# Value stage of a decoder layer: chunk loads issued in pieces between the weight blocks

## The edit

The two DMAs of a chunk become six: four of activations (two tiles, 256 KB each) and two of gates (four tiles, 512 KB each, in rows of 512 B where there were rows of 1 KB). In the loop over the weight blocks each piece is issued at a block of its own, as soon as the tiles that used its place are made: activations ahead of blocks 6, 10, 14 and 18 of a chunk's sixteen, gates ahead of 12 and 20. Before, both loads stood together ahead of one block. VectorE's wait at the first tile of a chunk counts six landings in place of two. The first two chunks are still loaded ahead of the stage's first weight block, in twelve DMAs instead of four, and the wait for all stored activations stands at block 6 instead of block 20.

```diff
--- before.py
+++ after.py
@@ -480,15 +480,17 @@
                 first_of_stage(a[name], base)
                 rest_of_stage(a[name], base, blocks)
 
-            def load_chunk(n):
-
-                c = n % 2
-                sp.dma_start(actc[:, c].rearrange("p (i t) n -> p i (t n)", t=2),
-                             act_d[CHUNK // 2 * n:CHUNK // 2 * (n + 1)].rearrange("i p n -> p i n")
-                             ).then_inc(chunk_loaded[c], 16)
-                sp.dma_start(gc[:, c].rearrange("p b i t -> p b (i t)"),
-                             gd_d[:, :, n * CHUNK * 32:(n + 1) * CHUNK * 32].rearrange("b p n -> p b n")
-                             ).then_inc(chunk_loaded[c], 16)
+            def load_act(m, j):
+
+                sp.dma_start(actc[:, m % 2, 2 * j:2 * j + 2, :].rearrange("p t n -> p (t n)"),
+                             act_d[CHUNK // 2 * m + j]).then_inc(chunk_loaded[m % 2], 16)
+
+            def load_gates(m, h):
+
+                at, half = (m * CHUNK + h * CHUNK // 2) * 32, CHUNK // 2
+                sp.dma_start(gc[:, m % 2, :, h * half:(h + 1) * half, :].rearrange("p b i t -> p b (i t)"),
+                             gd_d[:, :, at:at + half * 32].rearrange("b p n -> p b n")
+                             ).then_inc(chunk_loaded[m % 2], 16)
 
             first_of_stage(a["w_u"], U0)
             rest_of_stage(a["w_u"], U0, U_BLOCKS - 8)
@@ -497,20 +499,28 @@
             for c in range(2):
                 sp.wait_ge(gd_stored[c], 16 * (NP // 64))
                 sp.wait_ge(act_stored[c], 16 * (CHUNK // 2))
-            load_chunk(0)
-            load_chunk(1)
+            for m in range(2):
+                for j in range(CHUNK // 2):
+                    load_act(m, j)
+                for h in range(2):
+                    load_gates(m, h)
 
             v_blocks = a["v_rows"].rearrange("(p i) (r c) -> i r p c", p=P, r=2)
             for n in range(V_BLOCKS):
                 s = n % 4
-                if n % (2 * CHUNK) == 4 and n > 2 * CHUNK:
-                    m = n // (2 * CHUNK) + 1
-                    if m < P // CHUNK:
-                        if m == 2 or n == 2 * CHUNK + 4:
-                            for c in range(2):
-                                sp.wait_ge(act_stored[c], 16 * (P // 4))
-                        sp.wait_ge(c_made, CHUNK * (m - 1))
-                        load_chunk(m)
+                if n == 6:
+                    for c in range(2):
+                        sp.wait_ge(act_stored[c], 16 * (P // 4))
+                for j in range(CHUNK // 2):
+                    m, late = divmod(n - 6 - 4 * j, 2 * CHUNK)
+                    if late == 0 and 0 <= m and m + 2 < P // CHUNK:
+                        sp.wait_ge(c_made, CHUNK * m + 2 * j + 2)
+                        load_act(m + 2, j)
+                for h in range(2):
+                    m, late = divmod(n - 12 - CHUNK * h, 2 * CHUNK)
+                    if late == 0 and 0 <= m and m + 2 < P // CHUNK:
+                        sp.wait_ge(c_made, CHUNK * m + (h + 1) * CHUNK // 2)
+                        load_gates(m + 2, h)
                 sp.wait_ge(lo_done, V0 + n - 3)
                 sp.dma_start(raw[:, s, :], v_blocks[n // 2, n % 2]).then_inc(raw_loaded[s], 16)
 
@@ -1613,7 +1623,7 @@
 
                 c = i // CHUNK % 2
                 if i % CHUNK == 0:
-                    dve.wait_ge(chunk_loaded[c], 32 * (i // CHUNK // 2 + 1))
+                    dve.wait_ge(chunk_loaded[c], 16 * (CHUNK // 2 + 2) * (i // CHUNK // 2 + 1))
                 TT(cf[:, i % 3, :].rearrange("p (b t) -> p b t", t=32),
                    actc[:, c, i % CHUNK, :].rearrange("p (b t) -> p b t", t=32), gc[:, c, :, i % CHUNK, :], ALU.mult
                    ).then_inc(c_made, 1)
```

## What the kernel has to compute

```python
def peer_ffn(xn, w_q, k1, k2, wu, wv):            # shortened
    ...
        act = jax.nn.gelu(jnp.einsum('td,thkd->thk', xb, wu[eidx]).astype(jnp.float32))
        coef = (gate * act).astype(xb.dtype)
        return jnp.einsum('thk,thkd->td', coef, wv[eidx])
```

## Where the time went without the edit

| | |
|---|---|
| median of 3 runs | 3047.66 us (3044.07 to 3059.76) |
| profiled execution: time, span | 3048.37 us, 3046.8 us |
| TensorE busy, mean granted clock | 96% of the span, 0.985 |
| VectorE, ScalarE busy | 66%, 45% |
| value stage, from first to last of its matmuls | 2318.5 to 3041.3 us of the span |
| TensorE's waits in it: for `cf_lo` (line 1626) | 11.5 us in 5 waits, the longest 2.6 us |
| ScalarE's waits in it: for a landed `raw` block | 188.4 us in 80 waits |

### Profiler output for the unedited kernel

One profiled execution on the slowest core, in us unless ns is written; L12 is line 12 of the kernel. 1 busy time (PEld: TensorE's weight loads), 2 busy tenths in 40 slices (PEclk: granted clock), 3 DMA queues, 4 the chain that ended last, 5 costly groups with the idle time before them and its releaser, 6 DMA issues.

```text
span 3046.8 us, 53823 instructions
## 1 busy us (share of the span) xinstructions
PE 2937.2 (96%) x20956; PEld 2736.0 (90%) x20956; DVE 2017.3 (66%) x2976; ACT 1374.8 (45%) x1861; POOL 245.8 (8%) x279
## 2 busy tenths in 40 slices
PE   6999999899799999998999999999999999999999
PEld 6899999788788899998999999999998888777777
DVE  5637888664332346546799967777755777777776
ACT  4443333463343333343444447777754444444443
POOL 0000000000000001000111111011100111101010
PEclk9999999999999999999999999999999999999999
DMA  5687885348669978775877788888887999999986
GB/s 213 212 279 273 286 281 180 126 146 319 218 233 374 353 266 313 256 281 204 290 289 274 274 285 313 304 322 322 321 297 255 343 340 349 327 334 327 334 320 192
DMA packets 227208, 855.01 MB, mean 281 GB/s; under 512 B 24592, under 2 KB 47136, under 8 KB 205248
## 3 DMA queue, kind: packets, MB, share of 16 engines
q1 hardware_dynamic: 182768, 563.68, 52.7%
q0 software_dynamic: 26528, 245.79, 22.0%
q10 hardware_dynamic: 17712, 42.78, 3.7%
HBM read 800.44 MB, written 139.26 MB: 308 GB/s over the span
## 4 chain that ended last, share of the span: by engine, by line
PE 84%; DVE 7%; DMA 5%; ACT 2%; issue 1%; DVEq 1%; SPq 0%; POOL 0%; ACTq 0%
PE ps L1673 19%; PE ps L1675 19%; PE ps L1674 19%; PE ps L2189 6%; PE ps L2191 6%; PE ps L2190 6%; DMA raw<-in_v_rows 3%; DVE w_lo L987 2%; PE ps L2154 2%; DMA kv<-in_k_units 1%; ACT w_hi L647 1%; PE ps L1862 1%; PE ps L1857 1%; DVE rows L1475 0%; PE ps L1975 0%
## 5 line engine op out<-in xcount | busy, mean ns | idle before, releaser
L987 DVE TENSOR_TENSOR w_lo<-raw,w_hi 128x1024 fp32r<-128x1024 f32 x864 | 1057.0, 1224 | 879.5 <-ACT w_hi L647 873.1
L647 ACT ACTIVATE w_hi<-raw 128x1024 fp32r<-128x1024 f32 x864 | 912.1, 1058 | 1380.8 <-PE ps L1675 1029.7
L1673 PE MATMUL ps<-xs_hi,w_hi 128*128 128x320 f32 (+1 forms) x4416 | 1330.6, 301 | 15.1 <-DVE xs_lo L1459 5.7
L1674 PE MATMUL ps<-xs_lo,w_hi 128*128 128x320 f32 (+1 forms) x4416 | 1314.1, 298 | 0.0
L1675 PE MATMUL ps<-xs_hi,w_lo 128*128 128x320 f32 (+1 forms) x4416 | 1314.1, 298 | 0.0
L1673 PEld LDWEIGHTS ps<-xs_hi,w_hi 128*128 128x128 f32 x4416 | 840.8, 190 | 37.2 <-issue 26.2
L1674 PEld LDWEIGHTS ps<-xs_lo,w_hi 128*128 128x128 f32 x4416 | 841.2, 190 | 0.4
L1675 PEld LDWEIGHTS ps<-xs_hi,w_lo 128*128 128x128 f32 x4416 | 840.6, 190 | 0.0
L2189 PE MATMUL ps<-w_hi,cf_hi 128*128 128x512 f32 x1024 | 404.1, 395 | 11.5 <-DVE cf_lo L1626 11.5
L2191 PE MATMUL ps<-w_hi,cf_lo 128*128 128x512 f32 x1024 | 403.4, 394 | 0.0
L2190 PE MATMUL ps<-w_lo,cf_hi 128*128 128x512 f32 x1024 | 403.2, 394 | 0.0
(11 more groups left out here) (314 smaller groups left out, 2173.2 us busy)
## 6 DMA issues: line engine op xcount, KB each, us to landing
raw<-in_w_u SPq DMA_DIRECT2D x256, 512.0 KB, 4.6
raw<-in_v_rows SPq DMA_DIRECT2D x256, 512.0 KB, 6.7
raw<-in_w_gate_oproj SPq DMA_DIRECT2D x136, 512.0 KB, 5.5
raw<-in_w_proj SPq DMA_DIRECT2D x120, 512.0 KB, 4.9
o_sw_k<-in_sw_k POOLq DMA_DIRECT2D x32, 1020.0 KB, 7.7
o_sw_v<-in_sw_v POOLq DMA_DIRECT2D x32, 1020.0 KB, 7.5
kv<-in_k_units SPq DMA_DIRECT2D x104, 256.0 KB, 6.1
kv<-in_v_units SPq DMA_DIRECT2D x104, 256.0 KB, 7.3
```

Source lines behind the costliest of these rows:

```text
L647: A(w_hi[:, s, :], raw[:, s, :], ACT.Copy).then_inc(hi_done, 1)
L987: TT(w_lo[:, s, :], raw[:, s, :], w_hi[:, s, :].bitcast(F32), ALU.subtract).then_inc(lo_done, 1)
L1673: pe.matmul(out, a_hi, b_hi, start=start, stop=False)
L1674: pe.matmul(out, a_hi, b_lo, start=False, stop=False)
```

## Measured

The kernel now needs 0.7% less time.

The changed kernel takes 3029.18 us (median of 6 runs, 3023.37 to 3034.61) where the kernel before took 3052.61 us in the runs beside it (6 runs, 3044.07 to 3059.76). The ratio is 0.993, 95% interval 0.9911 to 0.995: faster by 0.5 to 0.9%. The profiled executions took 3028.82 and 3048.37 us, 19.55 us apart.

The account below looks back on a forecast made before the run. TensorE was taken to set the value stage's pace. Removing all five stalls gave 3047.7 - 21.6 = 3026 us; 2 us left for a remaining stall and the stage's start made 3028 us, range 3022 to 3046.

Parts of the forecast that it names:

- The forecast that all five waits of TensorE go: Value stage: all five TensorE stalls for the last coefficient split, 11.5 us idle in the profile before, should go.
- A block behind a piece was to land in some 10 us: Value stage: a weight block behind one piece lands in some 10 us, inside what is hidden now.
- the 1 to 3 us that one piece was to add: Value stage's load queue: each 256 KB or 512 KB piece puts 1 to 3 us before the next weight block.
- The size of the loss: Value stage: 722.8 us against 701.2 us for 3072 undisturbed matmuls, so 21.6 us lost to stalls.
- the slow clock: Matmuls near stalls in the value stage: part ran at 1.2 instead of 2.4 GHz, costing 10.1 us.
- The allowance for a remaining stall: Value stage: 2 us kept for one remaining stall and for the start, where twelve loads stand before the first blocks.
- The cause as named: Value stage: a weight block queued behind a whole 2 MB chunk took 15.20 us to land, against a 6.7 us median.
- The rival, a slower kernel through shorter gate rows: Chunk loads: 512 B gate rows cost 3.8 us in each of 14 chunks, adding 53 us: 3079 us; slower: chance 0.09.

## Afterwards

### Why the prediction was right, and which of its terms were off

**The main cause.** In the kernel before, 2 MB of activations and gates stood in one queue in front of one 512 KB weight block. In five of 14 cases, with 1 MB gathers of another queue 3.1 to 4.3 us before the chunk and 5.3 to 7.0 us after it, that block landed 13.8 to 15.2 us after its issue, and TensorE stopped. In the other nine it landed within 13.1 us, and TensorE did not stop. The changed kernel has no block above 9.6 us, no wait of TensorE in the stage, and a stage of 703.2 us instead of 722.8. What does it is where the transfers stand: the same six pieces issued together took 3061.13 us, while the two old 1 MB transfers, only set eight blocks apart, took 3031.43 us against 3047.46 us for the kernel before.

The Trainium skill's page "DMA: Bandwidth & Descriptors" says in "Queues, rings and completion order" that each DMA engine takes the descriptors of one ring in order and goes round between the queues that have work. The runs are in line with both halves: the block landed late behind the chunk ahead of it in its own queue, and with most of the other queue's gathers left out its worst landing fell from 15.2 to 12.0 us.

**The forecast that all five waits of TensorE go: right.** A block behind a piece was to land in some 10 us, and that held too (9.6 us at worst); the 1 to 3 us that one piece was to add were not measured by themselves. The prediction put one or two weight blocks between two pieces. By the code it is two or four, which makes the forecast safer and no other term different.

**The size of the loss: 2 us too large.** The prediction took 0.2283 us per matmul from 368 matmuls counted in 84.00 us, hence 701.2 us for an undisturbed stage and 21.6 us of loss. Undisturbed, the 3072 matmuls take 703.2 us, 0.2289 each; a count in a window is off by up to one at its edges, and 3072 times that error is 2 us. The loss was 19.6 us: 11.5 idle and 8.1, not 10.1, for the rest. The prediction gave all of this rest to the slow clock. In the trace of before, 32 matmuls, eight after each of four of the five waits, started 0.43 us apart instead of 0.23, which costs 6.3 us. At each of the five restarts the matmuls around the wait also stand 0.28 us further apart than the idle time and the usual spacing explain, 1.4 us in all. The last 0.4 us are not accounted for.

**The allowance for a remaining stall: not needed.** The prediction kept 2 us for one and for a late start of the stage. No stall remained, and the first weight block was ready for its split at 2311.18 us instead of 2310.67 while TensorE was in its transposes until 2318.6. The two errors of 2 us cancelled, so the forecast of 3028 us lies closer to 3029.18 than its terms deserve. There is luck in its start too: 3047.7 us was the median of three runs, and the kernel before had a median of 3052.61 us in the six runs beside the change and of 3047.46 us in 27 later ones. By these medians the gain is 23.4 or 18.3 us; the 19.6 us of the two profiled executions lie between.

**The cause as named: incomplete.** The prediction blamed the whole chunk alone. With 61 of the 64 gathers left out, the same whole chunks in the same place stalled nothing (3030.61 us). The prediction left the gathers out, though they stand in the profile before.

**The rival, a slower kernel through shorter gate rows: its price was wrong.** It read the 3.8 us by which gates landed later than activations as the cost of their short rows, and so 53 us if rows of 512 B cost the same again. Those 3.8 us were the activations ahead in the queue: with the two set eight blocks apart, gates of 1 MB landed in 9.3 us and activations in 9.5. The queue's packets rose from 182768 to 200176, but their time did not. This is the queue in the kernel before and then in the changed one (packets, MB, share of 16 engines' span):

```profile
q1 hardware_dynamic: 182768, 563.68, 52.7%
...
q1 hardware_dynamic: 200176, 563.69, 53.0%
```

Of spans of 3046.8 and 3027.3 us these shares are 1606 and 1604 us.

The same skill page, in "Bandwidth", advises batches of at least 1 MiB for three quarters of the peak rate. In a good stretch of the changed kernel, with chunks in pieces of 256 and 512 KB, all transfers together moved 347 GB/s; with chunks in whole megabytes they had moved 348. So here the smaller batches cost no rate that TensorE needed.

### What to carry to other kernels

Where one queue carries both a stream that an engine waits for and bulk loads with time to spare, count the bytes that stand in front of one block of the stream, and add what other queues may move at that moment; keep the sum below what the stream's lead hides. Spread the bulk loads over the stream rather than cut them: two transfers set apart did as much as six pieces, and six pieces in one place did nothing. Read the worst landing beside the median: 6.7 us looked safe in both kernels, and the stalls showed in 15.2 against 9.6 us. Mind also when a block is issued: with all six pieces in one place no block took over 13.4 us to land, and TensorE stopped ten times.

### What the runs showed of the hardware

An issue can hold its queue for long. In the value stage most issues from SyncE take 0.33 us, but single ones took up to 4.88 us in the kernel before and up to 6.36 us with the six pieces in one place, against at most 1.95 us with the pieces spread (from 2318 us on). What lengthens them is not shown; the one of 4.88 us was that of the weight block right behind a chunk. With the six pieces in one place the weight block was late before it was even issued: ahead of one such block the six issues held the queue for 5.51 us.

A short stop of TensorE can cost well over half its own length again, but need not. After a wait of 2.41 us in the kernel before, eight matmuls went 0.43 us apart instead of 0.23, from about a microsecond after the restart, which is the step from the 2.4 to the 1.2 GHz level and costs 1.6 us (start, length, what):

```profile
2688.29 0.50 PE L2189 MATMUL ps<-w_hi,cf_hi 128*128 128x512 f32 x1 [2.41 <-DVE cf_lo L1626]
...
2689.33 0.63 PE L2190 MATMUL ps<-w_lo,cf_hi 128*128 128x512 f32 x1
2689.76 0.63 PE L2191 MATMUL ps<-w_hi,cf_lo 128*128 128x512 f32 x1
```

After a wait of 2.20 us in the same run it stayed up. That window (busy us by engine, granted clock, DMA share, GB/s):

```profile
2962.00:2970.00 8.00, 5.89 (x26) 4.84 (x27) 7.41 (x8) 4.80 (x7) 0.00 (x0) 1.00 0.62 210
```

The equally long window of the 2.41 us wait, from 2686 us, had a clock of 0.79 and 18 matmuls instead of these 26.
